# Norms in front of linears: every second block's multiplication split between GpSimd and ScalarE

### Which function is being tuned?

```python
def layer_norm(x, g, b):
    mu = jnp.mean(xf, axis=-1, keepdims=True)
    var = jnp.mean(jnp.square(xf - mu), axis=-1, keepdims=True)
    y = (xf - mu) * lax.rsqrt(var + LN_EPS) * g + b

def rms_norm(x, w):
    y = xf * lax.rsqrt(jnp.mean(xf * xf, axis=-1, keepdims=True) + EPS)
    return y * w
...
x = layer_norm(ALPHA * x + 0.5 * swiglu(x, ...), ln1_g, ln1_b)     # first block
proj = x @ w_in
o_b = silu(layer_norm(c, conv_ln_g, conv_ln_b))
mix = concatenate([o_a, o_b]) @ w_out
x = layer_norm(ALPHA * x + mix, ln2_g, ln2_b)                      # in front of the second feed-forward
...
h = rms_norm(x, norm1_w) * (1 + scale) + shift                     # second block, in front of w_in and of the queries
...
hn = rms_norm(rms_norm(x, final_norm_w), norm1_w)                  # the second block's last norm, the third block's first
```

### Which lines change?

In five norms (those of full width with a bias whose result is split for a linear: in front of the first block's input projection, after its convolution, in front of its second feed-forward, and twice in the second block) and in the double norm ahead of the third block, odd blocks are multiplied by the token's factor on GpSimd. The norm's weight of these blocks becomes the scale of ScalarE's bias pass; the double norm has no such pass, so ScalarE gets one more for each odd block, in place. Even blocks stay on VectorE. Blocks of the program with such a front get a GpSimd part.

```diff
@@ class Norm
+        self.shared = width == T and parts is not None and bias is not None and not root_in_bank
...
+    def by_pool(self, k):
+        return self.shared and k % 2 == 1
+
+    def slot_free(self, engine, k):
+        if self.dst is None and k >= self.slots:
+            engine.wait_ge(self.lo_ready, self.lo_from + k - self.slots + 1)
+
+    def pool(self, pool):
+        if not self.shared:
+            return
+        x = self.dst if self.center else self.src
+        pool.wait_ge(self.rstd_ready, 1)
+        for k in range(1, self.kb, 2):
+            self.slot_free(pool, k)
+            self.p.nc.gpsimd.tensor_tensor(self.out(k), x[:, k, :], self.rstd, ALU.mult).then_inc(self.pool_scaled, 1)
...
         for k in range(kb):
-            act.wait_ge(self.scaled, k + 1)
-            if self.bias is not None:
-                nc.scalar.activation(self.out(k), self.out(k), self.func, bias=self.bias[:, k:k + 1]).then_inc(self.done, 1)
+            if self.by_pool(k):
+                act.wait_ge(self.pool_scaled, k // 2 + 1)
+                nc.scalar.activation(self.out(k), self.out(k), self.func, bias=self.bias[:, k:k + 1],
+                                     scale=self.gain[:, k:k + 1]).then_inc(self.done, 1)
+            else:
+                act.wait_ge(self.scaled, k // 2 + 1 if self.shared else k + 1)
+                if self.bias is not None:
+                    nc.scalar.activation(self.out(k), self.out(k), self.func, bias=self.bias[:, k:k + 1]).then_inc(self.done, 1)
...
-            if k < kb:
-                if self.dst is None and k >= self.slots:
-                    dve.wait_ge(self.lo_ready, self.lo_from + k - self.slots + 1)
+            if k < kb and not self.by_pool(k):
+                self.slot_free(dve, k)
                 nc.vector.scalar_tensor_tensor(out=self.out(k), in0=x[:, k, :], scalar=self.gain[:, k:k + 1],
                                                in1=self.rstd, op0=ALU.mult, op1=ALU.mult).then_inc(self.scaled, 1)
...
@@ class TwiceNormed
+    def pool(self, pool):
+        pool.wait_ge(self.inverted, 1)
+        for k in range(1, DB, 2):
+            self.p.nc.gpsimd.tensor_tensor(self.squares[:, k, :], self.x[:, k, :], self.scale[:, 0, :], ALU.mult) \
+                .then_inc(self.pool_scaled, 1)
...
         for k in range(DB):
-            act.wait_ge(self.scaled, k + 1)
+            if k % 2:
+                act.wait_ge(self.pool_scaled, k // 2 + 1)
+                nc.scalar.activation(self.squares[:, k, :], self.squares[:, k, :], ACT.Copy, scale=self.both[:, k:k + 1]) \
+                    .then_inc(self.weighted, 1)
+                act.wait_ge(self.weighted, k // 2 + 1)
+            else:
+                act.wait_ge(self.scaled, k // 2 + 1)
...
-            if k < DB:
+            if k < DB and k % 2 == 0:
                 nc.vector.scalar_tensor_tensor(out=self.squares[:, k, :], in0=self.x[:, k, :], scalar=self.both[:, k:k + 1],
                                                in1=self.scale[:, 0, :], op0=ALU.mult, op1=ALU.mult).then_inc(self.scaled, 1)
...
@@ def run, def linear, def projections
+        @block.gpsimd
+        def _(pool):
+            for stage in front:
+                stage.pool(pool)
```

More of the change, by code:

```diff
@@ L157, in __init__ @@
         self.hi_ready, self.lo_ready = p.sems(ctx, "hi_ready", "lo_ready")
+    def pool(self, pool):
+        pass
     def tensor(self, pe):
@@ L247, in __init__ @@
             ctx, "eps_set", "rms_ready", "rstd_ready", "scaled", "sq_used")
+        self.shared = width == T and parts is not None and bias is not None and not root_in_bank
+        if self.shared:
+            (self.pool_scaled,) = p.sems(ctx, "pool_scaled")
         if self.sums_of == kb:
@@ L348, in vector @@
                     .then_inc(self.lo_ready, 1)
-        dve.wait_ge(self.scaled, kb)
+        dve.wait_ge(self.scaled, kb // 2 if self.shared else kb)
+        if self.shared:
+            dve.wait_ge(self.pool_scaled, kb // 2)
         if first_weights is not None and self.sums_of == 1:
@@ L371, in __init__, with pool @@
         self.prepared, self.sq_ready, self.paired, self.summed, self.merged, self.rooted, self.inverted, self.scaled, \
-            self.hi_ready, self.lo_ready, self.renewed = p.sems(
+            self.hi_ready, self.lo_ready, self.renewed, self.pool_scaled, self.weighted = p.sems(
                 ctx, "prepared", "sq_ready", "paired", "summed", "merged", "rooted", "inverted", "scaled", "hi_ready",
-                "lo_ready", "renewed")
+                "lo_ready", "renewed", "pool_scaled", "weighted")
+    def pool(self, pool):
+        pool.wait_ge(self.inverted, 1)
+        for k in range(1, DB, 2):
+            self.p.nc.gpsimd.tensor_tensor(self.squares[:, k, :], self.x[:, k, :], self.scale[:, 0, :], ALU.mult) \
+                .then_inc(self.pool_scaled, 1)
     def tensor(self, pe):
@@ L395, in scalar @@
             .then_inc(self.rooted, 1)
+        act.wait_ge(self.prepared, 3)
         for k in range(DB):
-            act.wait_ge(self.scaled, k + 1)
+            if k % 2:
[5 more added lines that the diff above has]
+                act.wait_ge(self.scaled, k // 2 + 1)
             nc.scalar.activation(self.parts.hi[:, k, self.first:self.first + T], self.squares[:, k, :], ACT.Copy) \
@@ L427, in vector @@
         second_weights()
-        dve.wait_ge(self.scaled, DB)
+        dve.wait_ge(self.scaled, DB // 2)
+        dve.wait_ge(self.pool_scaled, DB // 2)
     def renew(self, dve, n):
@@ L520, in _ @@
                 stage.vector(dve)
+        @block.gpsimd
+        def _(pool):
+            for stage in stages:
+                stage.pool(pool)
 def linear(p, name, w, kb, nb, x, act_out=None, dve_out=None, width=T, x_from=0, slots=RING,
```

### Where does the old version spend its time?

How to read it: one execution, slowest core, us unless ns; L and a number is a source line. 1 busy time by engine, 2 the same in 40 slices (tenths; PEclk the granted TensorE clock), 3 DMA queues, 4 the chain that set the end, 5 groups by cost and what they waited for, 6 DMA issues and landing times. The chain is left out here.

```text
span 3929.5 us, 49677 instructions
## 1 busy us (share of the span) xinstructions
PE 3642.0 (93%) x18733; PEld 3149.0 (80%) x18733; DVE 2580.7 (66%) x4179; ACT 1156.6 (29%) x1992; POOL 351.8 (9%) x285
## 2 busy tenths in 40 slices
PE   8999888899989997999999989999989989789998
PEld 7878665588756685899999989999968949677786
DVE  4556685655556666598999868888866546656544
ACT  2100223211014232133678843333332113402200
POOL 0000001000000020012213212323200000000000
PEclk9999999999999998999999999999989989899999
DMA  4324310233341102168889889999922211022232
GB/s 156 96 82 173 110 36 22 93 96 97 137 148 60 37 1 76 59 206 290 291 294 323 307 298 356 350 355 353 330 95 91 62 34 54 1 86 92 84 113 75
DMA packets 201103, 591.13 MB, mean 150 GB/s; under 512 B 23360, under 2 KB 81600, under 8 KB 198976
## 3 DMA queue, kind: packets, MB, share of 16 engines
q1 hardware_dynamic: 164048, 454.34, 34.7%
q0 software_dynamic: 36864, 134.23, 9.5%
HBM read 536.07 MB, written 52.43 MB: 150 GB/s over the span
## 5 line engine op out<-in xcount | busy, mean ns | idle before, releaser
L90 DVE TENSOR_TENSOR w_lo<-w_ring,w_hi 128x1024 fp32r<-128x1024 f32 (+1 forms) x336 | 424.5, 1263 | 11.5
L90 DVE TENSOR_TENSOR split_lo<-expert_tiles,split_hi 128x1024 fp32r<-128x1024 f32 x256 | 312.8, 1222 | 135.6 <-ACT split_hi L3057 92.8
L648 DVE CAST w_hi<-w_ring 128x1024 fp32r<-128x1024 f32 (+1 forms) x272 | 194.1, 714 | 304.2 <-PE banks L600 288.0
L600 PE MATMUL banks<-x_hi,w_hi 128*128 128x512 f32 x896 | 353.2, 394 | 25.9 <-DVE x_lo L90 24.7
L2729 PE MATMUL up_ps<-h_hi,split_hi 128*128 128x384 f32 x1024 | 351.3, 343 | 14.7 <-DVE split_lo L90 12.5
L3043 PE MATMUL out_ps<-w_hi,split_hi 128*128 128x384 f32 x1024 | 343.7, 336 | 9.8 <-DVE w_lo L90 9.7
L600 PE MATMUL banks<-x_lo,w_hi 128*128 128x512 f32 x896 | 351.4, 392 | 0.0
L600 PE MATMUL banks<-x_hi,w_lo 128*128 128x512 f32 x896 | 351.2, 392 | 0.0
L2729 PE MATMUL up_ps<-h_hi,split_lo 128*128 128x384 f32 x1024 | 344.6, 337 | 0.0
L2729 PE MATMUL up_ps<-h_lo,split_hi 128*128 128x384 f32 x1024 | 344.5, 336 | 0.0
L3043 PE MATMUL out_ps<-w_lo,split_hi 128*128 128x384 f32 x1024 | 343.2, 335 | 0.0
(11 more groups left out here) (638 smaller groups left out, 7731.7 us busy)
## 6 DMA issues: line engine op xcount, KB each, us to landing
expert_tiles<-peer_u SPq DMA_DIRECT2D x128, 512.0 KB, 5.1
expert_tiles<-peer_v SPq DMA_DIRECT2D x128, 512.0 KB, 5.6
w_ring<-w_in SPq DMA_DIRECT2D x104, 512.0 KB, 3.6
w_ring<-ffn_up SPq DMA_DIRECT2D x88, 512.0 KB, 3.6
w_ring<-w_ff SPq DMA_DIRECT2D x64, 512.0 KB, 3.8
ada_ring<-w_ada SPq DMA_DIRECT2D x48, 512.0 KB, 6.1
peer_acts<-act_ring SPq DMA_DIRECT2D x128, 192.0 KB, 5.5
peer_gates<-staging SPq DMA_DIRECT2D x12, 2048.0 KB, 10.9
```

The source lines that it names most:

```text
L90: return nc.vector.tensor_tensor(self.lo[at], value, self.hi[at].bitcast(F32), ALU.subtract)
L600: last = nc.tensor.matmul(banks[:, j, s, 0:n], a[:, u % 2, k, :], b[:, g * kg + k, x_from + c:x_from + c + n], start=(g == 0 and k == 0 an ...
L648: nc.vector.tensor_copy(w_parts.hi[:, u % 2], ring[:, u % slots]).then_inc(hi_ready, 1)
```

### What were the times without the change?

| | |
|---|---|
| time, median of 3 runs | 3932.45 us (3930.39 to 3935.6) |
| span of the profiled execution | 3929.5 us |
| PE busy (matmuls) | 3642.0 us, 93% |
| DVE busy (VectorE) | 2580.7 us, 66% |
| ACT busy (ScalarE) | 1156.6 us, 29% |
| POOL busy (GpSimd) | 351.8 us, 9% |

### What did the forecast say?

The prediction took ScalarE's back-to-back passes to bound the norms with bias, so VectorE's relief becomes idle time. With 1.6 us lost to weight columns and 1.3 us won in the double norm, it forecast 3932 us, range 3927 to 3937.

### Faster or slower?

Run time stayed within half a per cent, up by 0.22%.

The changed kernel takes 3938.08 us (3932.98 to 3944.89, 18 runs) against 3930.69 us (18 runs) of the kernel before: ratio 1.0022, 95% interval 1.0015 to 1.0028. The medians lie 7.4 us apart; by the interval of the ratio the change costs 5.9 to 11.0 us. The time lies 1.1 us above the range that was given. The profiled executions, one of each kernel, differ by 10.6 us in span.

The account below looks back on a forecast made before the run.

Parts of the forecast that it names:

- Step 1: Norms with bias: GpSimd needs about 1.27 us per 512 columns, ScalarE asks every 2.55 us, so GpSimd keeps ahead.
- Step 2: Norm before the second feed-forward: the first remainder can start some half microsecond earlier, the last hangs on ScalarE as before.
- Step 3: ScalarE's passes with bias: a weight column beside the bias costs 0.09 us each, 1.6 us over 18 odd blocks.
- Step 4: Double norm ahead of the third block: up to 0.26 us saved a block, 2 us; TensorE may pass on 1 to 1.5.
- The sum: Whole launch: 1.6 us lost in weight columns, 1.3 us won in the double norm, nothing the measurement resolves.
- The way to slower that was named: GpSimd blocks take 3.5 us, ScalarE waits about 1 us at each of 22, about 3953 us; slower had chance 0.08.

### Why was the prediction wrong?

**The main cause: GpSimd's multiplications and VectorE's instructions with two inputs in SBUF do not run beside each other.** (SBUF is the memory that holds the kernel's tiles; the banks into which its matrix products go lie in another, PSUM.) The prediction took the multiplications that VectorE gave up for idle time and let GpSimd work in it at no cost to VectorE; this is the step that failed. VectorE's busy time rose by 8.7 us with 22 instructions less: each VectorE instruction that met a multiplication of GpSimd in the norm in front of the second feed-forward, from 764.4 to 770.7 us, took 1.75 to 1.85 us instead of 0.68 to 0.75. Where GpSimd only multiplied the token's factor by itself beside unchanged work, four VectorE products took 5.97 us instead of 2.74 and the launch 0.41% more (0.26 to 0.56); where it wrote zeros instead, 2.74 us and no change (ratio 0.9998). With the change's products back on VectorE and all else of it kept, the loss was gone (0.9993, interval 0.9984 to 1.0002).

The Trainium skill, page "SBUF — State Buffer", section "Who interferes with whom", states it: a VectorE instruction with two SBUF inputs contends with a GpSimd instruction that reads SBUF, and not with one that only writes it. The two runs beside unchanged work agree, with 5.97 us for four products beside multiplications and 2.74 us beside fills. The same page of the Trainium skill, section "SBUF: two separate sides", says that who starts first holds the port for the whole instruction. That the wait is about as long as the other's instruction fits a row of the kernel before, shown next (5.05 us beside 4.51); by the start of the records the order does not agree, as VectorE's first product starts 0.05 us ahead of GpSimd's and is still the one that waits.

The trace of the kernel before already held the warning, in another stage (start and duration in us; the second line has the shortest, median and longest time in ns):

```profile
1386.06 4.51 POOL L2160 TENSOR_TENSOR N_l<-N,masks 128x2048 f32<-128x2048 f32 x1 [242.59 <-SPq L2137]
L2216 DVE TENSOR_TENSOR N_l<-N,masks x4: 678/680/5045, 1386.1 to 1392.2; 128x512 f32<-128x512 f32 x4
...
1414.76 4.84 POOL L2160 TENSOR_TENSOR N_l<-N,masks 128x2048 f32<-128x2048 f32 x1 [7.41 <-PE bank_a L2185]
1416.50 0.69 DVE L2240 TENSOR_TENSOR X<-X,bank_a 128x512 f32<-128x512 f32 x1 [1.29 <-PE bank_a L2197]
```

The first of four equal VectorE multiplications of two SBUF tiles meets GpSimd's of 4.51 us and takes 5.05 us; the other three (minimum and median of the second line) take 0.68. VectorE's subtraction of a PSUM bank runs beside the same GpSimd work in 0.69 us.

**Step 1, GpSimd keeps ahead of ScalarE: right in its outcome, wrong in its size.** 1.27 us a block were taken from half of a tile of 1024; beside VectorE it was 1.60 us in the norm before the second feed-forward. There ScalarE waited for no block of GpSimd. The price fell on VectorE's side.

**Step 2, the first remainder comes half a microsecond earlier and the last hangs on ScalarE as before: this failed.** That ScalarE bounds these norms was right, and that is why the delay of the first product reached the end. In the norm before the second feed-forward the first remainder started 0.8 us later instead of earlier, the first product came 1.1 us late, and ScalarE, running without a pause, carried those 1.1 us to its last block. This norm is 1.46 us longer: 1.10 of late start and 0.36 of weight columns. The two input projections and the norm after the convolution lose 1.57 to 1.86 us, of which 0.1 to 0.5 lie behind the last remainder, on TensorE: in the norm after the convolution the first eviction comes 1.84 us after the last remainder instead of 1.35, as TensorE's granted clock in that stretch was 0.56, near its lower level of 1.2 GHz, where before it had risen to 1.00, the 2.4 GHz, as the last remainder came. In front of the queries 3.0 us are lost: 1.94 of late start, since the split of weights ahead of the first product met GpSimd as well, 0.36 of weight columns and 0.7 behind the last remainder. (The prediction has ScalarE's last pass of the norm before the second feed-forward end at 771.77 us; its row ends at 771.23 + 0.63 = 771.86, which changes nothing.)

**Step 3, the weight column costs ScalarE 0.09 us: right.** Passes with bias took 0.71 us, with bias and weight 0.80; with ScalarE's part alone kept the norms of eight blocks with a bias grew by 0.36 to 0.38 us, four times 0.09. The Trainium skill, page "ScalarE: Activation LUTs", section "What ACT_TABLE_LOAD costs", gives about 93 ns for each pointer operand of a column; the trace agrees, with 0.09 us.

**Step 4, the double norm gains 1 to 1.5 us: this failed.** It lost 1.74 us. VectorE had half the multiplications, but its first four instructions took 1.76 to 1.86 us each, and ScalarE waited 1.95 us for the fifth block. With the products on VectorE and ScalarE's extra passes kept it was only 0.17 us longer than before, so the extra passes cost little, and the rest goes to the two engines holding each other up. VectorE kept all its multiplications in that run; what the split would give if they did not hold each other up, no run shows.

**The sum.** Forecast were 1.6 us lost and 1.3 won; lost were, in the order of the launch, 1.86 + 1.77 + 1.46 + 1.57 + 3.00 + 1.74 = 11.4 us by the traces, where the launch shows 5.9 to 11.0. Between the norms the two traces drift both ways: of the 1.86 us lost at the first norm 0.6 are left when the next one's reciprocal ends, and 1.0 more is lost between that norm and the third. How much of this belongs to the change was not followed.

**The way to slower that was named had the cause but the wrong victim.** It let the two engines hinder each other so that GpSimd's blocks take 3.5 us and ScalarE waits at every one of 22, 3953 us, with a chance of 0.08. They hinder each other, but by one instruction at a time: GpSimd's block rose to 1.60 us only, and most of the loss in a norm with bias is the delay of VectorE's first product, once in a norm. In the double norm the wait for VectorE's fifth block comes on top.

### What carries over to other kernels?

Work moved from VectorE to GpSimd does not run beside VectorE's remaining work while VectorE's instructions read two tiles of SBUF and GpSimd's read there too: count its time as added to VectorE's, not as taken off it, and look first at which instruction of VectorE the others wait for at that moment. Before the change is made, look in the trace at hand for VectorE instructions that already run beside GpSimd: here one took 5.05 us where its three equals took 0.68. Where the stage is bound by a third engine that runs without pause, nothing is won by relieving VectorE, but a late first block is paid in full. Putting the two engines in another order mostly moves the wait to another place: with GpSimd held back until VectorE's first product was done, the launch was still 0.19% slower than before (0.10 to 0.28), and with the change as it stands 0.22% (0.15 to 0.28).

### What did the runs show of the hardware?

- With the change, a GpSimd multiplication of 128x512 float32 with two SBUF inputs adds 1.0 to 1.1 us to each VectorE instruction of 128x512 with two SBUF inputs that it meets (0.68 to 0.75 us alone, 1.75 to 1.85 us together); where its two inputs are one tile it adds 0.8 to 0.9 (1.52 to 1.63 us). One of 128x2048 (4.51 us) adds 4.4 us (0.68 to 5.05). A fill of a 128x512 tile by GpSimd (four in 2.27 us) adds nothing.
- A VectorE subtraction with one input in SBUF and one in PSUM is not held up: it takes 0.69 us beside a GpSimd multiplication of 4.84 us.
- In the norm before the second feed-forward VectorE was the one that waited, although both were released by the same reciprocal and its first product's record starts 0.05 us before GpSimd's (764.36 and 764.41 us): it took 1.85 us, GpSimd's 1.26, the shortest of its four. So the start in a record doesn't tell who goes first.
